# Loading the older cache rows in eight DMAs of 16 partitions instead of six of 128

## The diff under test

The six DMAs of `load_old` become eight. DMA i fills partitions 16 i to 16 i + 15, and in each of them all six columns at once: partition 16 i + g receives the rows (r, g, i) for r = 0 to 5. The source of one DMA is 96 single rows, the destination 16 partitions of 18 KB. The keys then stand in the order (r, i, g) in which the bias is computed, so the copy of `s_bias` needs no swap and is one instruction. The two waits that count DMAs (16 for each) follow: the old rows of K are 8 DMAs a batch instead of 6, V is 9 instead of 7.

```diff
             def load_old(cache, sb, b, done):
 
-                old = cache[b][:, 0:PAST - REC, :].rearrange("o (r g i) d -> r (o g) i d", r=6, g=16)
-                for r in range(6):
-                    sp.dma_start(sb[:, 4 + r, :], old[r, :, 0:8]).then_inc(done, 16)
+                old = cache[b][:, 0:PAST - REC, :].rearrange("o (r g i) d -> i (o g) r d", r=6, g=16)
+                for i in range(8):
+                    sp.dma_start(sb[16 * i:16 * i + 16, 4:KB, :], old[i]).then_inc(done, 16)
...
             dve.wait_ge(sb_done, 1)
-            v_.tensor_copy(s_bias[0:96, 0:REC], ps[0:96, 0:REC])
-            v_.tensor_copy(s_bias[0:96, NCACHE:SB], ps[0:96, NCACHE:SB])
-            V(v_.tensor_copy(s_bias[0:96, REC:NCACHE].rearrange("q (r g i) -> q r i g", r=6, g=16),
-                             ps[0:96, REC:NCACHE].rearrange("q (r i g) -> q r i g", r=6, i=8)))
+            V(v_.tensor_copy(s_bias[0:96, :], ps[0:96, 0:SB]))
             dve.sem_inc(sb_ready, 1)
...
                 if kt == 1:
-                    pe.wait_ge(k_old_in, b * 96 + 96)
+                    pe.wait_ge(k_old_in, b * 128 + 128)
...
-                pe.wait_ge(v_in, b * 112 + 112)
+                pe.wait_ge(v_in, b * 144 + 144)
```

## The program it belongs to

```python
BRANCHES = ((128, 1), (512, 4), (2048, 16))      # (w, d): positions t, t-d, ..., t-w
...
for w, d in BRANCHES:
    nj = w // d
    j = jnp.arange(nj + 1)
    idx = n_past + jnp.arange(n_new)[:, None] - j[None, :] * d
    logits = jnp.einsum('bthe,btjhe->bhtj', q, kg).astype(jnp.float32) * scale
    logits = logits + jnp.transpose(bias).astype(jnp.float32)[None, :, None, :]
```

## The kernel as it stood

| | |
|---|---|
| runs | 1728.92, 1729.14, 1724.05 us; median 1728.92 |
| profiled execution | 1728.92 us, its span 1727.1 us |
| PE busy | 1574.4 us, 91% |
| DVE, ACT busy | 29%, 15% |
| DMA | 523.45 MB, mean 303 GB/s |
| queue of SP and others (hardware) | 515.84 MB, its packets take 81.0% of 16 engines' span |

### One profiled run, no edit

How to read it: one execution, slowest core, us unless ns; L and a number is a source line. 1 busy time by engine, 2 the same in 40 slices (tenths; PEclk the granted TensorE clock), 3 DMA queues, 4 the chain that set the end, 5 groups by cost and what they waited for, 6 DMA issues and landing times.

```text
span 1727.1 us, 22194 instructions
## 1 busy us (share of the span) xinstructions
PE 1574.4 (91%) x7660; PEld 638.6 (37%) x7661; DVE 500.1 (29%) x1115; ACT 253.6 (15%) x451; POOL 14.4 (1%) x24
## 2 busy tenths in 40 slices
PE   5999897767677899999999999999999999999994
PEld 1655654534334233333333333333333333333331
DVE  2110443423336212322322322223223223222235
ACT  0000432322101101111111110111111111111110
POOL 0000100000000000000000000000000000000000
PEclk9999779988796799999999999999999999999997
DMA  9859529999493476999999986899999999976860
GB/s 337 309 233 285 172 98 260 267 265 264 129 292 137 161 262 230 390 395 404 397 397 405 408 343 219 334 373 401 405 399 400 398 402 389 406 298 241 334 250 31
DMA packets 104020, 523.45 MB, mean 303 GB/s; under 512 B 10316, under 2 KB 10629, under 8 KB 65882
## 3 DMA queue, kind: packets, MB, share of 16 engines
q1 hardware_dynamic: 102010, 515.84, 81.0%
q0 software_dynamic: 1984, 7.26, 1.4%
HBM read 519.60 MB, written 3.46 MB: 303 GB/s over the span
## 4 chain that ended last, share of the span: by engine, by line
PE 81%; DMA 10%; DVE 5%; SPq 2%; issue 1%; ACT 0%; POOL 0%; DVEq 0%; ACTq 0%; POOLq 0%
PE ps L1436 29%; PE ps L1490 15%; DMA arena<-in_cache_v 7%; PE ps L1379 6%; PE ps L1067 6%; PE ps L1363 6%; PE ps L1131 5%; PE ps L1420 4%; PE ps L1292 3%; PE ps L1128 2%; DMA arena<-in_ln_b 2%; SPq L372 1%; DMA arena<-in_w_ada 1%; PE ps L1098 1%; PE ps L1312 1%
## 5 line engine op out<-in xcount | busy, mean ns | idle before, releaser
L1436 PE MATMUL ps<-arena 128*64 128x512 f32 x2240 | 509.7, 615 | 0.0
L1436 PEld LDWEIGHTS ps<-arena 128*64 128x64 f32 x2240 | 162.7, 141 | 346.1 <-issue 346.1
L1490 PE MATMUL ps<-arena 128*64 128x512 f32 x1120 | 254.4, 598 | 3.2 <-DVE arena L996 1.3
L1067 PE MATMUL ps<-arena 128*128 128x128 f32 (+4 forms) x1170 | 175.4, 288 | 60.1 <-DVE arena L761 13.4
L1067 PEld LDWEIGHTS ps<-arena 128*128 128x128 f32 (+4 forms) x1170 | 129.9, 146 | 146.3 <-issue 80.8
L1014 DVE TENSOR_SCALAR arena<-ps 128x512 f32<-128x512 f32 x35 | 24.2, 691 | 535.6 <-PE ps L1436 535.6
L1490 PEld LDWEIGHTS ps<-arena 128*64 128x64 f32 x1120 | 75.3, 136 | 176.4 <-issue 176.4
L974 DVE TENSOR_TENSOR arena<-arena,ps 128x512 f32<-128x512 f32 (+1 forms) x198 | 124.0, 678 | 55.7 <-PE ps L1379 44.4
L1379 PE MATMUL ps<-arena 64*128 64x512 f32 x444 | 122.1, 635 | 0.0
L1363 PE MATMUL ps<-arena 128*64 128x512 f32 (+1 forms) x444 | 108.7, 609 | 2.4 <-DVE arena L962 2.4
L623 ACT ACTIVATE arena<-arena 128x512 f32<-128x512 f32 x35 | 22.1, 630 | 516.1 <-DVE arena L1014 516.1
(11 more groups left out here) (212 smaller groups left out, 879.5 us busy)
## 6 DMA issues: line engine op xcount, KB each, us to landing
arena<-in_w_up SPq DMA_DIRECT2D x256, 1024.0 KB, 8.6
arena<-in_w_down SPq DMA_DIRECT2D x128, 1024.0 KB, 7.1
arena<-in_w_ada SPq DMA_DIRECT2D x12, 2048.0 KB, 14.5
arena<-in_cache_k SPq DMA_DIRECT2D x48, 384.0 KB, 11.9
arena<-in_cache_v SPq DMA_DIRECT2D x48, 384.0 KB, 13.5
arena<-in_w_in SPq DMA_DIRECT2D x6, 2048.0 KB, 19.8
arena<-in_cache_k SPq DMA_DIRECT2D x8, 1536.0 KB, 18.0
arena<-in_cache_v SPq DMA_DIRECT2D x8, 1536.0 KB, 9.7
```

Source lines behind the costliest of these rows:

```text
L1067: return nc.tensor.transpose(o, i, ident[0:n, 0:n])
L1436: ins = mm(bank(2 * v + part)[64 * h:64 * h + 64], xe_t[:, v, at:at + 64], up_w[:, k, FF * part + 512 * h:FF * part + 512 * h + 512], star ...
L1490: ins = mm(bank(3 - v)[64 * h:64 * h + 64], lhs, dn_w[:, kk, 512 * h:512 * h + 512], start=kk == 0, stop=kk == KC - 1)
```

## On the chip

New time over old: 1.059, so slower.

The changed kernel takes 1837.6 us (median), the kernel before 1726.5 in the same comparison: a ratio of 1.059, 95% interval 1.054 to 1.064. It is 111 us slower; 125 had been forecast, 1854 us with a range of 1775 to 1930. The runs of the changed kernel lie between 1824 and 1845 us, those of before between 1722 and 1729. On record are 23 executions of the changed kernel, from 1809.9 to 1846.7 us; those more than 1.5% above the lowest, two of these four and the profiled one among them, count as slow and are left out of the ratio, but even the lowest is 80 us above the highest of before.

The account below looks back on a forecast made before the run. The DMA stream was taken to bound the batch loop: 13 old-row loads at 9.6 us more each give +125 us, s_bias copy and issues 0, so 1728.9 + 125 = 1854 us, range 1775 to 1930.

Parts of the forecast that it names:

- The stage: Loop over 8 sample batches: set by the DMA stream, 29.9 us a pass, PE only 6 us a pass behind.
- The rate: Old-row loads into 16 partitions: half of 245 GB/s, 122, because width of the destination counts.
- The size: Old-row loads: 19.3 us each, 9.6 more; 13 on the path, +125 us in sum.
- the split: One pass of the batch loop: old load 9.6 us, recent load 4.0, twice their sum 27.3 against 29.9 measured.
- second rival: Old loads: engines partly spread over partitions, 150 to 200 GB/s, +80 to +28 us, 1757 to 1809; 10%.
- The count of 13: Old-row loads on the path: K of batches 2 to 7 and V of batches 1 to 7; three earlier loads hidden.
- The waits: PE's seven waits for the cache in the batch loop: sum to about 42.5 + 125 us, part on cache_k.
- A quarter of the full rate: Rival for old loads: some 97 GB/s, 24.3 us a load, +191 us, 1920 us; 22%.
- No change: Rival for old loads: engines spread until width does not matter, 245 GB/s stays, 1729 us; 5%.
- faster: Rival for old loads: 18 KB side by side in a partition gives 391 GB/s, gain capped at 42.5 us, 1686 us; 8%.
- the floor of 66 GB/s: Rival for old loads: nothing better than the 8-partition loads' rate, 35.8 us each, +341 us, 2070 us; 5%.
- The old load of before: Six 128-partition DMAs at 245 GB/s: source in 16 groups, one per engine, pressing on about half the ways into memory.

Follow-up runs that it names:

- the spread and the source runs: Changed kernel with each DMA's 16 partitions 8 apart: 1767.8 us; changed kernel with 6 neighbouring source rows per partition, same destination: 1862.5 us.
- the run with K alone: Changed kernel with the old rows of V loaded as in the kernel before, only K in the new way: 1829.1 us.
- with neighbouring rows: Kernel before, but each of its six 128-partition DMAs reads 128 neighbouring rows instead of 16 groups of 8: 1711.3 us, ratio 0.985.
- the version that is 45 us faster than before: Changed kernel with partition p taking 16-row group p of all 128, by two 128-partition loads and a third for the rest: 1680.6 us, ratio to before 0.974.

## Looking back

### Why the prediction was right, point by point

- **The stage.** Right. The batch loop was bound by the DMA stream, and all but 6.5 us of the 110.9 arose before the last V landed. The 6.5 are no more than the spread that kernels of the same routing show behind the last V, 1259 to 1266 us. One detail was missed: the stream does pause, from about 440 to 452 us before and 538 to 546 after, ahead of the last V's load, which waits for its buffer.
- **The rate.** Half of 245 GB/s, 122, was forecast; 117 to 126 was measured in the first passes, and wide loads still pass at about 400 (401 in 356 to 358 us). The reason given, the width of the destination, is what the spread and the source runs showed for the larger part of the loss; with the 16 partitions spread, 40 of the 104 us stayed, and their cause is open.
- **The size.** 9.6 us for each of 13 loads was too much. Up to the V at 352.8 there are 6 loads on the path and 52.7 us, 8.8 each; from there to the end 7 loads and 51.7 us, 7.4 each. So the term that was mis-sized is the extra price of a load, and in two ways. First, the price before: a pass took 29.9 us and not the 27.3 of the split, and with 4.0 for a recent load that leaves 10.9 for an old one and not 9.6. In the pass of 47.9 us the same sum leaves 19.9, and the difference is 9.0. Second, the rate was taken as constant. In the changed kernel it rises from 123 to 140 and 148 GB/s while the stream runs on, and is 129 again after a pause; in before it falls a little, from 247 (312 to 318 us) to 226 (430 to 436 us). From the V at 498.8 to that at 539.8 two loads cost only 12.3 us more than before. The rise is a little of the second rival (partly spread engines), which the prediction gave 10% and only as a whole. That engines drift apart is an inference from these rates.
- **The count of 13.** K loads are on the path as V loads are: the run with K alone gave 10.6 us for each of 6. That run also shows that the prices do not simply add up, since the 13 together cost 8.0 each. The loads of batch 0 and K of batch 1 are hidden, as forecast: the scores of batch 0 start at 247.56 us after, 247.67 before.
- **The issues.** Forecast 0.54 us each and hidden. They take 0.32, and are hidden.
- **The copy.** Nothing was forecast, nothing came.
- **The waits.** Forecast 42.5 + 125 = 167.5 us on V and K; measured 131.9. The stage is longer by 104, but only 89 of it is in these waits: TensorE's own work in it, from 255 us to the landing of the last V, grew from 150.0 us busy to 166.1 at the lower clock (7.28 us for the 60 matmuls of L1289 at 357.62, 6.46 for those at 322.90 in the earlier trace rows).
- **The rivals.** A quarter of the full rate (97 GB/s, 1920 us): too slow; 16 partitions made 117 to 127. The 104 GB/s of the Trainium skill, "SBUF — State Buffer", section "Door 1: The DMA port swizzle", by which 1899 us was estimated, is too low here too. No change, faster, and the floor of 66 GB/s did not come. Faster was refuted in its reason too: at 16 partitions 18 KB side by side in a partition made nothing quick, and at 128 pieces of 3 KB already ran at 392 to 404 GB/s, against 436 for 18 KB. Its cap, the 42.5 us of waiting, was too low: with neighbouring rows the last V landed 54 us earlier, 40 from the waits (2.4 left) and 14 from TensorE's own work, which fell from 150.0 to 136.4 us busy. Its clock is 1.00 over 300 to 375 us there, 0.91 in before.
- **The old load of before.** The prediction's reading, that its 16 groups of source rows halve the rate, led to the version that is 45 us faster than before.

### What to carry to other kernels

When the DMA engines are full and move well under what they reach elsewhere in the same trace, look at the partitions that one load fills and at whether its source is one even step over as many rows as it has partitions. Of the cache loads here only those with 128 partitions and such a source ran at about 400 GB/s; splitting a load into narrow ones that together cover all 128 did not make up for it, even with all of them in the queue. And when an experiment feeds other values into a kernel whose work depends on them, read its stage and not its total.

### What the runs showed of the hardware that was not expected

96 partitions with an even source (226 GB/s) are hardly better than 32 (209) or 64 (195), and 128 double it (392 to 436). Sixteen partitions 8 apart (203) are about as good as 32 neighbours. Pieces of 3 KB are not slow by themselves: at 128 partitions they run at 392 to 404 GB/s, against 436 for 18 KB. And the rate of loads into 16 neighbouring partitions is not constant: it rose from 123 to 148 GB/s in some 260 us of an unbroken stream and began again at 129 after a pause.
